# Four tiles of the first feed-forward group as half-size products

## The edit

In the first group of the first layer, tiles 4 to 7 become fast tiles; tiles 0 to 3 stay plain. The activation sums of this layer move from the down products into tiles 1 and 2: ScalarE's eight copies behind its part of tile 1, VectorE's four sums behind its part of tile 1, the four roundings and rests behind tile 2. The weight sums of the first fast tile stand behind tile 2 on VectorE, their rounding in tile 3 on ScalarE, and their rests behind tile 3 on VectorE. In the other layers the order stays. The diff, with the parts on TensorE, ScalarE and VectorE:

```diff
@@ -91,7 +91,7 @@
 
 def fast_tiles(q, g):
 
-    return range(0 if g else 2, F_GROUPS[g][1]) if q or g else range(0)
+    return range(0 if g else 2 if q else 4, F_GROUPS[g][1])
 
 
 S1, S2, S3, S4 = range(4)
@@ -170,8 +170,7 @@
             for t in fast_tiles(q, g):
                 pairs[c + 2 * t] = pairs[c + 2 * t + 1] = m
                 m = m + 1
-            if fast_tiles(q, g):
-                low += range(c + RING, c + 2 * fn + RING)
+            low += range(c + (RING if q or g else 2 * RING), c + 2 * fn + RING)
             c = c + 2 * fn
             if fn < KT:
                 short += range(c, c + 8)
@@ -701,17 +700,18 @@
                                 ins.then_inc(par_tr, 1)
                             if not q and j == 2:
                                 spread(0)
-                    if fast_tiles(q, g):
+                    if not (q or g):
+                        for c in range(n + RING, n + 2 * RING):
+                            chunk(At(c), u_hi, u_lo)
+                        for c in range(n + 2 * RING, n + 2 * fn, 2):
+                            fast_pair(At(c), PAIR[c], q)
+                    else:
                         if g:
                             for j in (0, 2):
                                 fast_pair(At(n + j), PAIR[n + j], q)
                         with pe.Fori(1, fn // 2) as i:
                             for j in (0, 2):
                                 fast_pair(At(n + j, i), i * 2 + (PAIR[n + RING + j] - 2), q)
-                    else:
-                        with pe.Fori(1, fn // 2) as i:
-                            for j in range(4):
-                                chunk(At(n + j, i), u_hi, u_lo)
                     n = n + 2 * fn
                     pe.wait_ge(f_ready, F_TILES * f + f0 + fn - 2)
                     if end and g == len(F_GROUPS) - 1:
@@ -1212,31 +1212,31 @@
                             keep_rstd(q)
                         act.wait_ge(taken, n + RING + 1)
                         silu()
-                        if fast:
+                        if q:
                             for j in T_ORDER:
                                 round_summed(q, j)
                         act.wait_ge(taken, n + 1 + RING + 1)
                         high_tile(0)
-                        next_weights(n + 2)
-                        if fast:
-                            act.wait_ge(t_split, T_COUNT * (FAST[q] + 1))
-                            for half in range(2):
-                                sums_rounded(PAIR[n + RING], half)
-                        act.wait_ge(taken, n + 2 + RING + 1)
-                        silu()
-                        next_weights(n + 3)
-                        act.wait_ge(taken, n + 3 + RING + 1)
-                        high_tile(1)
-                        if not fast:
-                            act.wait_ge(par_set, 3)
-                            for t in range(2, fn):
-                                c = n + 2 * t
-                                next_weights(c)
-                                act.wait_ge(taken, c + RING + 1)
-                                silu()
-                                next_weights(c + 1)
-                                act.wait_ge(taken, c + 1 + RING + 1)
-                                high_tile(t)
+                        for t in range(1, fast[0]):
+                            c = n + 2 * t
+                            next_weights(c)
+                            if q or t == 3:
+                                act.wait_ge(t_split, T_COUNT * (FAST[q] + 1))
+                                for half in range(2):
+                                    sums_rounded(PAIR[n + 2 * fast[0]], half)
+                            act.wait_ge(taken, c + RING + 1)
+                            silu()
+                            next_weights(c + 1)
+                            act.wait_ge(taken, c + 1 + RING + 1)
+                            high_tile(t)
+                            if not q and t == 1:
+                                act.wait_ge(x_set, KT)
+                                for k in range(KT):
+                                    source(q, k, G_FFN1 + k)
+                            elif not q and t == 2:
+                                for j in T_ORDER:
+                                    round_summed(q, j)
+                                act.wait_ge(par_set, 3)
                     for t in fast:
                         c = n + 2 * t
                         m = PAIR[c]
@@ -1257,10 +1257,6 @@
                     n = n + 2 * fn
                     end = g == len(F_GROUPS) - 1
 
-                    if not (q or g):
-                        for k in range(KT):
-                            a(tile(sums, k), tile(x, k), ACT.Copy, scale=col(G_FFN1 + k)).then_inc(t_src, 1)
-
                     for k in range(KT):
                         if more or not end or k < 4:
                             next_weights(n + k)
@@ -1275,12 +1271,9 @@
                                 act.wait_ge(sq_sum, 8 * q + k - 1)
                             a(squared[k % 2], tile(x, k), ACT.Square).then_inc(tile_squared, 1)
                             source(q + 1, k, gain + k)
-                        if not (q or g) and k in (3, 4, 5, 6):
-                            round_summed(q, T_ORDER[k - 3])
                         if end and joint:
                             a(tile(j_sq, k), tile(x, k), ACT.Square, scale=col(G_FINAL + k)).then_inc(j_squared, 1)
-                        if not end and k == (5 if q or g else 7):
-                            act.wait_ge(t_split, T_COUNT * (FAST[q] + 1))
+                        if not end and k == 5:
                             for half in range(2):
                                 sums_rounded(PAIR[n + 8], half)
                     n = n + 8
@@ -1778,38 +1771,40 @@
                         next_low(n)
                         if q:
                             norm_scale(q)
-                        if fast:
                             for j in T_ORDER:
                                 summed(q, j)
                         v.wait_ge(rstd_set, q + 1)
                         gate(n, 0)
                         up(n + 1, 0)
                         next_low(n + 1)
-                        if fast:
-                            weight_sums(n + RING)
+                        if q:
+                            weight_sums(n + 2 * fast[0])
                             for j in T_ORDER:
                                 rest_of_summed(q, j)
                         rest_of_tile(0, 0)
-                        next_low(n + 2)
-                        gate(n + 2, 1)
-                        if fast:
-                            for half in range(2):
-                                rest_of_sums(PAIR[n + RING], half)
-                        else:
-                            tables()
-                        up(n + 3, 1)
-                        next_low(n + 3)
-                        rest_of_tile(1, 1)
-                        if fast:
-                            weight_sums(n + RING + 2)
-                        else:
-                            for t in range(2, fn):
-                                c = n + 2 * t
-                                next_low(c)
-                                gate(c, t)
-                                up(c + 1, t)
-                                next_low(c + 1)
-                                rest_of_tile(t, t)
+                        for t in range(1, fast[0]):
+                            c = n + 2 * t
+                            next_low(c)
+                            gate(c, t)
+                            if q:
+                                for half in range(2):
+                                    rest_of_sums(PAIR[n + 2 * fast[0]], half)
+                            elif t == 1:
+                                tables()
+                            up(c + 1, t)
+                            next_low(c + 1)
+                            rest_of_tile(t, t)
+                            if not q and t == 1:
+                                for j in T_ORDER:
+                                    summed(q, j)
+                            elif not q and t == 2:
+                                for j in T_ORDER:
+                                    rest_of_summed(q, j)
+                                weight_sums(n + 2 * fast[0])
+                            elif not q:
+                                for half in range(2):
+                                    rest_of_sums(PAIR[n + 2 * fast[0]], half)
+                        weight_sums(n + 2 * fast[0] + 2)
                     for t in fast:
                         c = n + 2 * t
                         m = PAIR[c]
@@ -1861,16 +1856,11 @@
                             if k >= 3:
                                 result(k - 3)
                             continue
-                        if not (q or g):
-                            if k in (3, 4, 5, 6):
```

(7 more changed lines are left out.)

## The computation

```python
def rms_norm(x, g, eps=1e-6):
    xf = x.astype(jnp.float32)
    y = xf * lax.rsqrt(jnp.mean(xf * xf, axis=-1, keepdims=True) + eps)
    return (y * g.astype(jnp.float32)).astype(x.dtype)

def swiglu(h, w_gate, w_up, w_down):
    return (jax.nn.silu(h @ w_gate) * (h @ w_up)) @ w_down
...
    for l in range(DEPTH):
        x = x + 0.5 * swiglu(rms_norm(x, ffn1_norm[l]), ffn1_w_gate[l], ffn1_w_up[l], ffn1_w_down[l])
```

## Baseline

| | |
|---|---|
| time, median of 3 runs | 3405.09 us (3404.99 to 3406.38) |
| profiled execution: its own time | 3405.49 us |
| profiled execution: span | 3403.6 us |
| PE busy (TensorE matmuls) | 3355.5 us, 99% |
| DVE busy (VectorE) | 2436.0 us, 72% |
| ACT busy (ScalarE) | 1688.5 us, 50% |
| POOL busy (GpSimd) | 711.7 us, 21% |
| granted TensorE clock, mean | 0.994 of full speed |
| PE in the chain that ended last | 92% |

### One profiled run, no edit

How to read it: one execution, slowest core, us unless ns; L and a number is a source line. 1 busy time by engine, 2 the same in 40 slices (tenths; PEclk the granted TensorE clock), 3 DMA queues, 4 the chain that set the end, 5 groups by cost and what they waited for, 6 DMA issues and landing times.

```text
span 3403.6 us, 53424 instructions
## 1 busy us (share of the span) xinstructions
PE 3355.5 (99%) x20506; PEld 2914.4 (86%) x20506; DVE 2436.0 (72%) x3862; ACT 1688.5 (50%) x2687; POOL 711.7 (21%) x611
## 2 busy tenths in 40 slices
PE   9999999999999999999899999999999999999998
PEld 7899786879899889978687989977899898889987
DVE  5677797558677867878755867865687675567866
ACT  4455466346455645546534644544464453455543
POOL 0011194112011201119411201120220020031103
PEclk9999998999999999999999999999999999999999
DMA  5376442335676667644233657622275662228654
GB/s 162 95 183 144 110 106 60 108 88 139 151 173 149 144 151 180 139 110 106 62 112 87 143 144 171 155 86 63 75 166 146 146 165 83 63 80 187 149 143 112
DMA packets 657034, 428.40 MB, mean 126 GB/s; under 512 B 17456, under 2 KB 620488, under 8 KB 656840
## 3 DMA queue, kind: packets, MB, share of 16 engines
q1 hardware_dynamic: 617096, 317.08, 33.0%
q0 software_dynamic: 35712, 103.30, 16.7%
q10 hardware_dynamic: 4032, 5.51, 0.7%
HBM read 314.68 MB, written 2.10 MB: 93 GB/s over the span
## 4 chain that ended last, share of the span: by engine, by line
PE 92%; DVE 3%; POOL 2%; ACT 1%; issue 1%; DMA 0%; ACTq 0%; POOLq 0%; SPq 0%; DVEq 0%
PE bank L592 16%; PE bank L590 16%; PE bank L591 16%; PE bank L631 11%; PE bank L633 11%; PE bank L632 11%; PE bank L758 1%; PE bank L760 1%; PE bank L759 1%; PE bank L743 1%; POOL mem L2360 1%; PE bank L962 1%; POOL mem L2361 1%; PE bank L946 1%; PE bank L998 1%
## 5 line engine op out<-in xcount | busy, mean ns | idle before, releaser
L1171 ACT ACTIVATE w_hi<-raw 128x1024 fp32r<-128x1024 f32 (+2 forms) x403 | 365.6, 907 | 536.7 <-PE bank L592 518.4
L592 PE MATMUL bank<-h_hi,w_lo 128*128 128x512 f32 (+1 forms) x1568 | 609.2, 389 | 0.0
L590 PE MATMUL bank<-h_hi,w_hi 128*128 128x512 f32 (+1 forms) x1568 | 605.0, 386 | 0.7 <-DVE w_lo L1632 0.7
L591 PE MATMUL bank<-h_lo,w_hi 128*128 128x512 f32 (+1 forms) x1568 | 603.2, 385 | 0.0
L2405 POOL DMA_DIRECT2D w_lo<-raw x248 | 215.4, 869 | 1618.2 <-ACT w_lo L1179 1618.0
L1142 ACT ACTIVATE w_hi<-raw 128x1024 fp32r<-128x1024 f32 x199 | 209.0, 1058 | 408.7 <-PE bank L592 397.3
L590 PE MATMUL bank<-u_hi,w_hi 128*128 128x512 f32 x1008 | 403.6, 400 | 3.5 <-DVE u_lo L1636 2.0
L592 PE MATMUL bank<-u_hi,w_lo 128*128 128x512 f32 x1008 | 399.1, 396 | 0.0
L591 PE MATMUL bank<-u_lo,w_hi 128*128 128x512 f32 x1008 | 397.3, 394 | 0.0
L631 PE MATMUL bank<-t_hi,sum_hi 128*128 128x256 f32 x1368 | 379.9, 278 | 0.6 <-DVE sum_lo L1719 0.6
L632 PE MATMUL bank<-t_lo,sum_hi 128*128 128x256 f32 x1368 | 379.5, 277 | 0.0
(11 more groups left out here) (299 smaller groups left out, 7798.9 us busy)
## 6 DMA issues: line engine op xcount, KB each, us to landing
w_lo<-raw POOLq DMA_DIRECT2D x134, 512.0 KB, 6.6
raw<-in_w_in SPq DMA_DIRECT2D x96, 512.0 KB, 3.8
raw<-in_ffn_w_gate SPq DMA_DIRECT2D x88, 512.0 KB, 4.0
raw<-in_ffn_w_up SPq DMA_DIRECT2D x88, 512.0 KB, 5.2
raw<-in_ffn_w_down SPq DMA_DIRECT2D x64, 512.0 KB, 5.2
w_lo<-raw POOLq DMA_DIRECT2D x90, 256.0 KB, 4.0
raw<-in_w_gate SPq DMA_DIRECT2D x44, 512.0 KB, 4.0
raw<-in_w_up SPq DMA_DIRECT2D x44, 512.0 KB, 5.1
```

The lines of the kernel that those rows point to most:

```text
L590: mm(o, w_hi[:, s, w], rhs_hi[:, r], start=k == order[0], stop=False)
L591: mm(o, w_hi[:, s, w], rhs_lo[:, r], start=False, stop=False)
L592: ins = mm(o, w_lo[:, s, w], rhs_hi[:, r], start=False, stop=k == order[-1])
L1171: ins = a(w_hi[:, to % RING, part], raw[:, to % RING, part], ACT.Copy)
```

## Timing with the edit

The kernel needs nearly the same time, 0.21% more.

The kernel takes 3413.11 us (median of 14 runs, 3411.85 to 3415.37) against 3405.94 us of the kernel before (14 runs); the ratio is 1.0021, 95% interval 1.0014 to 1.0028. The change makes it slower by some 7 us. The profiled execution took 3411.87 us, its span is 3410.0 us: 6.4 us longer than before.

The account below looks back on a forecast made before the run. TensorE was taken to set the pace, but to wait for operands from a serial ScalarE and VectorE chain: 3405.1 - 5.6 (products) - 0.6 (old wait) + 12.7 (new waits) + 1.5 (slow clock) = 3413 us, range 3407 to 3418.

Parts of the forecast that it names:

- The gain of the products: TensorE, tiles 4 to 7 of the first group: half-size products give back 4 x 1.4 = 5.6 us.
- an old wait of TensorE: TensorE, second group's first wait for its rounded weight sums: 0.56 us in the old trace, forecast to go.
- The chain: ScalarE and VectorE, tiles 1 to 3: copies, sums, roundings and rests in order, from 48.86 to near 76.0 us.
- The waits: TensorE at the first group's half-size products: stands some 12.7 us longer, about 10 of them in one piece.
- The slow clock after the gap: TensorE after its long wait in the first group: the clock is low, an estimated 1.5 us added.
- The sum: Whole kernel: 3405.1 - 5.6 - 0.6 + 12.7 + 1.5 = 3413 us.
- The other side: ScalarE and VectorE overlap steps, operands ready by 63.3 us, only the gain left: 3399 us; faster by over 0.2%: 0.08.

## Afterwards

### Why the prediction was right

The main cause: the half-size products start before their operands can be ready. The activation sums, their roundings and the weight sums form one chain through ScalarE and VectorE, 26.5 us long, that starts when the second plain tile is rounded (48.5 us) and ends at 74.97; TensorE comes to the first product that reads them at 63.7 and stands for 11.24 us. With the activation sums left out the wait is 0.9 us and the kernel takes 3399.43 us instead of 3413.11.

- **The gain of the products**, 4 x 1.4 = 5.6 us, and 0.56 us of an old wait of TensorE for the rests of the second group's first weight sums: right. With only the last two tiles changed, and so 22 us more room, TensorE had no wait in the group and the kernel took 3402.00 us, 4.1 less than before, where two pairs and the old wait come to 3.4.
- **The chain**, added up from the lengths of its steps in the old trace, was to run from 48.86 to near 76.0 us; it ran from 48.51 to 74.97. A third of the microsecond is that earlier start. The steps of tiles 2 and 3 that stand between the sums took 2.9 us each, where 3.3 and 3.1 had been put, and the weight sums with their roundings 3.9 instead of 4.3; the activation roundings and rests took 5.6 instead of 5.4. The waits came to 11.24 and 0.29 us, where 12.7 was forecast, about 10 of them in one piece.
- **The slow clock after the gap**: granted 0.50 (1.2 GHz, the lower of its two levels) at 70 to 75 us, and twelve matmuls 0.21 us apart instead of 0.115: some 1.2 us, where 1.5 was estimated.
- **The sum**: -5.6 - 0.6 + 11.5 + 1.2 = 6.5 us; the spans of the two profiled executions differ by 6.4, the medians of the runs by 7.2. The forecast was 8 us from the earlier median of 3405.1, or 3413 us, and 3413.11 was measured. That it is so close is partly luck: the wait was put 1.2 us too long, and the median of the kernel before was itself 0.9 us higher with more runs. A fit of the sum to 0.1 us with the spans of two single executions is luck as well. So is that the time came out slower by over 0.2%, to which the forecast gave its largest chance, 0.55: the ratio, 1.0021, is only just past that, and its interval (1.0014 to 1.0028) holds both sides.
- **The other side**, that ScalarE and VectorE overlap the steps, the operands are ready by 63.3 us and only the gain is left, at 3399 us, did not come about; such a time was measured only with the activation sums left out, 3399.43 us. ScalarE and VectorE did not overlap the steps, because each waits for the other. VectorE stood 3.87 us for ScalarE's copies although tile 2's gate product lay ready, as its next instruction in order was the first sum. The Trainium skill, on the page "PSUM — Partial Sum Buffer", section "Engine vs sequencer instructions", says that the queues of ScalarE and VectorE are strict FIFO; this trace agrees, with that wait of 3.87 us. ScalarE then stood 3.65 us until VectorE, done with the sums, had scaled that gate product. With the eight copies alone moved to an earlier gap of ScalarE at 27 us, TensorE went on 4.0 us earlier (70.97 instead of 74.97). 1.4 us of that went to a longer stretch of slow clock, and the group's first down product came 2.7 us earlier. The median fell by 2.2 us, to 3410.87; with runs from 3406.77 to 3413.35 that is not known more closely.
- **That the move itself costs**, by delaying the plain tiles as well, is ruled out: with the sums moved into the plain tiles and all eight tiles plain, the kernel took 3406.54 us against 3406.14 before, a ratio of 1.0004 (0.9995 to 1.0013), and TensorE had no wait there. A plain tile reads none of the sums.

### What to carry to other kernels

Before work is put earlier to feed a faster form, write down when the consumer first reads it, and add up the chain that makes it, engine by engine in the order of their queues, from durations in the old trace; idle share of an engine (VectorE was 72% busy) says nothing of that. If the chain is longer than the room, either the first uses of the fast form must come later, as with two tiles instead of four, or a step must leave the chain. A preparation that hides well behind other work stops being free the moment something waits for its end.

### What the runs showed of the hardware

A shorter wait did not lose less to the clock. After 11.24 us without work TensorE ran at half rate from 74.97 to 77.67, twelve matmuls; after 6.42 us, in the kernel with the eight copies moved to an earlier gap, from 70.97 to 76.65, some 26 matmuls, so 1.4 us more. These are one execution each. And at the start of the program, where the two kernels are alike, the granted clock between 15 and 20 us was 1.00 in the trace of the changed kernel (first row) and 0.66 in that of the kernel with the earlier copies (second row; the columns are the stretch, its length, then busy us of PE, weight loads, DVE, ACT and POOL, PEclk, DMA share, GB/s):

```profile
15.00:20.00 5.00, 5.00 (x23) 4.02 (x22) 4.12 (x6) 5.00 (x9) 0.00 (x0) 1.00 0.39 93
```

```profile
15.00:20.00 5.00, 5.00 (x16) 3.91 (x16) 3.95 (x6) 5.00 (x9) 0.00 (x0) 0.66 0.39 100
```

That is 23 matmuls in 5 us against 16. The Trainium skill, on the page "TensorE: Matmul & The Clock Gate", section "Part 1: The HAM clock gate (the "warmup" mystery)", says that an idle TensorE is held at half rate and that the number of slow matmuls at a start differs from run to run; the traces agree, with the half rate after both waits and with 16 and 23 matmuls in the same 5 us of the start. Differences of one or two microseconds in this kernel are therefore not read from single executions.
